# The second MLP product of a one-core decoder layer as seven block products in place of eight

**Trace summary.** How to read it: one execution, slowest core, us unless ns; L and a number is a source line. 1 busy time by engine, 2 the same in 40 slices (tenths; PEclk the granted TensorE clock), 3 DMA queues, 4 the chain that set the end, 5 groups by cost and what they waited for, 6 DMA issues and landing times.

```text
span 1289.1 us, 24241 instructions
## 1 busy us (share of the span) xinstructions
PE 1211.1 (94%) x10336; PEld 1135.0 (88%) x10336; DVE 514.8 (40%) x845; ACT 442.0 (34%) x713; POOL 517.0 (40%) x262
## 2 busy tenths in 40 slices
PE   7999979989999879999999878999999999999998
PEld 7998869988889878778887657999999999999997
DVE  4157644472435345565566554623222000222001
ACT  5332321114463114455444333334443111343111
POOL 3384441263137574322223451544434343434340
PEclk9999989989999989999999999999999999999999
DMA  5410111641138786411113593422222222222222
GB/s 202 150 66 34 62 38 49 147 131 66 50 100 199 195 200 148 127 50 66 50 50 131 184 335 104 146 86 99 82 98 83 98 81 98 82 98 81 99 83 81
DMA packets 47688, 139.51 MB, mean 108 GB/s; under 512 B 4471, under 2 KB 16091, under 8 KB 47211
## 3 DMA queue, kind: packets, MB, share of 16 engines
q1 hardware_dynamic: 37234, 100.50, 23.1%
q0 software_dynamic: 10368, 37.75, 10.9%
HBM read 129.98 MB, written 8.49 MB: 107 GB/s over the span
## 4 chain that ended last, share of the span: by engine, by line
PE 76%; DVE 9%; DMA 8%; POOL 2%; ACT 2%; issue 2%; SPq 0%; DVEq 0%; ACTq 0%
PE PS L618 46%; PE PS L851 9%; PE PS L663 7%; DMA M<-cache_cmp_kv,idx 6%; PE PS L719 2%; PE PS L986 1%; PE PS L1015 1%; DMA M<-cache_slc_kv,idx 1%; PE PS L999 1%; POOL WL L2197 1%; DVE xT L1666 1%; PE PS L1044 1%; PE PS L814 1%; DVE M L1706 1%; PE PS L643 1%
## 5 line engine op out<-in xcount | busy, mean ns | idle before, releaser
L2197 POOL TENSOR_TENSOR WL<-M,WH 128x1024 fp32r<-128x1024 f32 x159 | 394.8, 2489 | 665.1 <-ACT WH L1193 664.9
L1193 ACT CAST WH<-M 128x1024 fp32r<-128x1024 f32 x159 | 165.8, 1047 | 271.7 <-DMA M<-weights 271.7
L618 PE MATMUL PS<-hH,WH 128*128 128x260 f32 x1040 | 214.0, 287 | 4.7 <-DVE M L1634 3.6
L618 PE MATMUL PS<-hH,WL 128*128 128x260 f32 x1040 | 211.5, 285 | 0.0
L618 PE MATMUL PS<-hL,WH 128*128 128x260 f32 x1040 | 211.3, 285 | 0.0
L618 PEld LDWEIGHTS PS<-hH,WH 128*128 128x128 f32 x1040 | 162.9, 191 | 7.9 <-issue 7.5
L618 PEld LDWEIGHTS PS<-hL,WH 128*128 128x128 f32 x1040 | 162.3, 191 | 0.0
L618 PEld LDWEIGHTS PS<-hH,WL 128*128 128x128 f32 x1040 | 162.3, 191 | 0.0
L851 PE MATMUL PS<-hH,WH 128*128 128x260 f32 x384 | 112.8, 294 | 2.3 <-ACT tmp L1349 1.4
L851 PE MATMUL PS<-hL,WH 128*128 128x260 f32 x384 | 109.5, 285 | 0.0
L851 PE MATMUL PS<-hH,WL 128*128 128x260 f32 x384 | 109.1, 284 | 0.0
(11 more groups left out here) (384 smaller groups left out, 2190.9 us busy)
## 6 DMA issues: line engine op xcount, KB each, us to landing
M<-weights SPq DMA_DIRECT2D x159, 512.0 KB, 3.2
M<-cache_win_kv POOLq DMA_DIRECT2D x7, 512.0 KB, 6.1
spill<-xT SPq DMA_DIRECT2D x1, 2080.0 KB, 8.5
M<-spill SPq DMA_DIRECT2D x1, 2080.0 KB, 7.8
M<-x_prompt SPq DMA_DIRECT2D x4, 512.0 KB, 5.5
con<-tables SPq DMA_DIRECT2D x1, 1437.5 KB, 11.9
M<-state_gla SPq DMA_DIRECT2D x2, 512.0 KB, 6.6
M<-state_hgrn SPq DMA_DIRECT2D x2, 512.0 KB, 10.9
```

Of the source, the lines that this page charges most:

```text
L618: last = mm(PS[:, bank + h, 0:HALF], w[:, slot_of(n), k, :], x[:, HALF * h:HALF * h + HALF], start=(start and k == k0 and w is WH and x is ...
L1193: nc.scalar.copy(WH[:, at].rearrange("p k n -> p (k n)"), WR[:, at]).then_inc(sem("w_hi"), 1)
L2197: p.tensor_tensor(WL[:, at].rearrange("p k n -> p (k n)"), WR[:, at], WH[:, at].rearrange("p k n -> p (k n)"), ALU.subtract).then_inc(sem( ...
```

**Timings so far.**

| what | value |
|---|---|
| median of 3 runs | 1290.46 us (1289.88 to 1294.84) |
| span of the profiled execution | 1289.1 us |
| PE busy | 1211.1 us, 94% of the span, 10336 matmuls |
| weight loads (PEld) | 1135.0 us, 88% |
| DVE busy | 514.8 us, 40% |
| ACT busy | 442.0 us, 34% |
| POOL busy | 517.0 us, 40% |
| PE's share of the chain that ended last | 76% (DVE 9%, DMA 8%) |
| first and last matmul that reads `uH` (second MLP product) | starts at 998.8 us and 1278.4 us |
| mean granted TensorE clock | 0.979 of full speed |

**Computes.**

```python
u = jax.nn.relu(jnp.einsum('bld,df->blf', rms_norm(x, n2), w1))
x = x + jnp.einsum('blf,fd->bld', u * u, w2)
```

**Modification.** The second MLP product is computed block by block in a Strassen-type scheme. The 1024 hidden features of one quarter are split into even and odd tiles, the 520 tokens into two halves, and the output tiles are taken in pairs. For each of the 16 groups `g` (4 quarters x 4 pairs of output tiles) seven block products `x` stand where eight stood. A block product is 4 blocks of the contraction x 3 high/low products = 12 matmuls into one bank. Its left operand is a raw 128 x 512 piece of weights or a sum of such pieces (four sums, on DVE, `pair_sums`); its right operand is a raw half-tile of the squared hidden features or one of four sums of them (on DVE, `t_sums`). The operands' high and low parts are formed after the sums: high parts on ScalarE, low parts of weights on GpSimd except product 6, whose low part DVE forms (`low_of`). DVE adds each finished product into the output tiles that contain it (`outputs`); ScalarE copies the first product of each group out of PSUM (`SNAP`). A weight slot now holds two half-chunks, one for a block product. The MLP runs in four quarters, each 8 hidden tiles and 28 block products; the first hidden tile of the next quarter comes ahead of the products. The program is unrolled on all engines where loops stood. Weights on the host are reordered for it, with no arithmetic.

The diff, cut to its core:

```diff
+MLP = [("u", t) for t in range(9)]
+for _q in range(4):
+    MLP += [("p", 4 * _q + _p, _x) for _p in range(4) for _x in range(7)]
+    MLP += [("u", t) for t in range(8 * _q + 9, min(8 * _q + 17, 32))]
+MLP_AT = {job: j for j, job in enumerate(MLP)}
+
+HALF_SLOT, FREE, _holder, _next = [], [], {}, 0
+for _j, _job in enumerate(MLP):
+    _mine = [(_next + i) % 8 for i in range(2 if _job[0] == "u" else 1)]
+    HALF_SLOT.append(_mine[0])
+    FREE.append(max(_holder[h] + 1 if h in _holder else 0 for h in _mine))
+    for h in _mine:
+        _holder[h] = _j
+    _next += len(_mine)
+
+LOADED = [sum(slot_of(n) == HALF_SLOT[MLP_AT["u", t]] // 2 for n in range(N_MLP))
+          + sum(HALF_SLOT[MLP_AT["u", e]] == HALF_SLOT[MLP_AT["u", t]] for e in range(t)) for t in range(32)]
+
+BY_DVE = (6,)
...
-        uH, uL = parts("uH", 0, 16), parts("uL", 16 * T, 16)
+        seven = lambda ap: ap.rearrange("p (o k t) -> p o k t", o=7, k=4)
+        uH, uL = seven(place("uH", 0, 14 * T)), seven(place("uL", 14 * T, 14 * T))
...
-        US = TH
+        US = [con[:, 256 + T * i:256 + T * (i + 1)] for i in range(4)]
+        TB = [M[:, 28 * T + 2 * T * i:28 * T + 2 * T * (i + 1)].rearrange("p (o t) -> p o t", o=4) for i in range(2)]
+        PR = [F[:, 2048 * i:2048 * i + 2048].rearrange("p (o c) -> p o c", o=4) for i in range(2)]
+        SNAP = [TH[0][:, HALF * i:HALF * i + HALF] for i in range(2)]
+        PSUMS = [SPARE[:, 2048 * i:2048 * i + 2048].rearrange("p (o c) -> p o c", o=4) for i in range(2)]
...
+        LEFT = [("raw", 0), ("sum", 1), ("sum", 2), ("sum", 0), ("raw", 1), ("raw", 3), ("sum", 3)]
+        RIGHT = [0, 4, 5, 3, 1, 6, 2]
+        SUM_READY = {0: 1, 2: 2, 1: 3, 3: 4}
+
+        def left(g, x):
+
+            kind, at = LEFT[x]
+            return (PR if kind == "raw" else PSUMS)[g % 2][:, at]
+
+        def bank_of(g, x):
+
+            return (2 + 4 * (g % 2) + (0, 1, 3, 2, 0, 3, 2)[x]) % 8
...
-            with sp.Fori(0, 15) as i:
-                for v in range(4):
-                    reload(N_MLP + 4 + v, i * 4, i * 4)
+
+            def load_tile(t):
+
+                j = MLP_AT["u", t]
+                n, at = N_MLP + 16 * (t // 8) + t % 8, HALF_SLOT[j] // 2
+                sp.wait_ge(*slot_free(j))
+                sp.dma_start(WR[:, at:at + 1], weights[:, n:n + 1]).then_inc(sem(f"raw{at}"), 16)
+
+            def load_pair(g):
+
+                n = N_MLP + 16 * (g // 4) + 8 + 2 * (g % 4)
+                if g >= 2:
+                    sp.wait_ge(sem("w_lo"), N_MLP + LOWS[MLP_AT["p", g - 2, 5]])
+                    sp.wait_ge(sem("psum"), 4 * (g - 1))
+                sp.dma_start(PR[g % 2].rearrange("p (n o) c -> p n (o c)", n=2), weights[:, n:n + 2])\
+                    .then_inc(sem(f"pair{g % 2}"), 16)
+
...
+                if job[0] == "p" and job[2] == 0 and job[1] < 14:
+                    load_pair(job[1] + 2)
...
-            for hf in range(2):
-                with pe.Fori(1 - hf, 4) as i:
-                    for q in range(4):
-                        if hf:
-                            pe.wait_ge(sem("y_free"), 12)
-                        pe.wait_ge(sem("w_lo"), hf * 32 + i * 4 + N_MLP + q + 1)
-                        pe.wait_ge(sem("u_free"), hf * 16 + i * 4 + q + 1)
-                        fm_unit(N_MLP + q, 2 * q, hk)
-                with pe.Fori(0, 2) as e:
-                    for f in range(4):
-                        for kq in range(2):
-                            pe.wait_ge(sem("u_free"), hf * 16 + 20)
-                            pe.wait_ge(sem("w_lo"), hf * 32 + e * 8 + N_MLP + 16 + 2 * f + kq + 1)
-                            pe.wait_ge(sem("u_lo"), hf * 16 + 8 * kq + 12)
-                            if kq == 0:
-                                pe.wait_ge(sem("y_free"), hf * 8 + e * 4 + f + 1)
-                            fm_unit(N_MLP + 2 * f + kq, 2 * f,
-                                    lambda k: (uH[:, 8 * kq + k], uL[:, 8 * kq + k]),
-                                    start=(kq == 0), stop=(kq == 1))
...
+                if t >= 4:
+                    pe.wait_ge(sem("u_free"), t - 3)
+                if t >= 9 and t % 8 in (1, 2, 3, 4):
+                    g = 4 * ((t - 1) // 8) - (2 if t % 8 < 3 else 1)
+                    pe.wait_ge(sem("y_acc"), 6 * g + 6)
+                at = HALF_SLOT[j] // 2
+                for k in range(KT):
+                    if t == 0:
+                        pe.wait_ge(sem("n2_h"), k + 1)
+                    for w, x in ((WH, hH), (WH, hL), (WL, hH)):
+                        for h in range(2):
+                            last = mm(PS[:, 2 * (t % 4) + h, 0:HALF], w[:, at, k, :], x[:, k, HALF * h:HALF * h + HALF],
+                                      start=(k == 0 and w is WH and x is hH), stop=(k == KT - 1 and w is WL))
+                last.then_inc(sem("prod"), 1)
...
+            def product(g, x, k0=0, k1=4):
+
+                j = MLP_AT["p", g, x]
+                q = g // 4
+                if k0 == 0:
+                    if x in BY_DVE:
+                        pe.wait_ge(sem("low_dve"), g + 1)
+                    else:
+                        pe.wait_ge(sem("w_lo"), N_MLP + LOWS[j])
+                    if x == 0:
+                        if g >= 2:
+                            pe.wait_ge(sem("y_acc"), 6 * g - 6)
+                        if g % 4 < 2:
+                            pe.wait_ge(sem("u_free"), min(8 * q + 7 + 2 * (g % 4), 32))
+                    if x == 4:
+                        pe.wait_ge(sem("snap"), g + 1)
+                    if x >= 5:
+                        pe.wait_ge(sem("y_acc"), 6 * g + x - 2)
+                h = HALF_SLOT[j]
+                for k in range(k0, k1):
+                    if g % 4 == 0 and x < 2:
+                        pe.wait_ge(sem("ub_lo"), 12 * q + 3 * k + (3 if x else 1))
+                    for w, u in ((WH, uH), (WH, uL), (WL, uH)):
+                        last = mm(PS[:, bank_of(g, x), 0:HALF], w[:, h // 2, 4 * (h % 2) + k, :], u[:, RIGHT[x], k],
+                                  start=(k == 0 and w is WH and u is uH), stop=(k == 3 and w is WL))
+                if k1 == 4:
+                    last.then_inc(sem("prod"), 1)
+
+            for job in MLP:
+                if job[0] == "u":
+                    hidden_tile(job[1])
+                elif job[1] == 12 and job[2] in (1, 2, 3):
+                    if job[2] == 1:
+                        for x in (1, 2, 3):
+                            product(12, x, 0, 3)
+                    product(12, job[2], 3, 4)
+                else:
+                    product(job[1], job[2])
...
+            def upper_job(j):
+
+                job = MLP[j]
+                if job[0] == "u":
+                    at = HALF_SLOT[j] // 2
+                    act.wait_ge(sem(f"raw{at}"), 16 * LOADED[job[1]] + 16)
+                    nc.scalar.copy(WH[:, at].rearrange("p k n -> p (k n)"), WR[:, at]).then_inc(sem("w_hi"), 1)
+                else:
+                    _, g, x = job
+                    act.wait_ge(*slot_free(j))
+                    if LEFT[x][0] == "raw":
+                        act.wait_ge(sem(f"pair{g % 2}"), 16 * (g // 2) + 16)
+                    else:
+                        act.wait_ge(sem("psum"), 4 * g + SUM_READY[LEFT[x][1]])
+                    nc.scalar.copy(half_slot(WH, j), left(g, x)).then_inc(sem("w_hi"), 1)
...
+            for j, job in enumerate(MLP):
+                if job[0] == "u":
+                    t = job[1]
+                    act.wait_ge(sem("u_free"), t + 1)
+                    if t >= 4:
+                        act.wait_ge(sem("ub_lo"), 3 * (t // 2 - 1))
+                    f(US[t % 4], UR[t % 2], ACT.Square).then_inc(sem("u_sq"), 1)
+                    if t % 8 == 1:
+                        hidden_upper(t, "e")
+                    if t % 2 == 0 and t % 8:
+                        hidden_upper(t, "e")
+                    if t % 2:
+                        hidden_upper(t, "o")
+                        hidden_upper(t, "t")
+                elif job[2] == 0:
+                    g = job[1]
+                    act.wait_ge(*jobs_done(j))
+                    if g:
+                        act.wait_ge(sem("y_acc"), 6 * g - 4)
+                    nc.scalar.copy(SNAP[0], PS[:, bank_of(g, 0), 0:HALF]).then_inc(sem("snap"), 1)
+                for e in range(4, len(MLP)):
+                    if FREE[e] == j + 1:
+                        upper_job(e)
...
+            def pair_sums(g):
+
+                raw, out = PR[g % 2], PSUMS[g % 2]
+                dve.wait_ge(sem(f"pair{g % 2}"), 16 * (g // 2) + 16)
+                if g >= 2:
+                    dve.wait_ge(sem("w_lo"), N_MLP + LOWS[MLP_AT["p", g - 2, 3]])
+                    dve.wait_ge(sem("low_dve"), g - 1)
+                v.tensor_tensor(out[:, 0], raw[:, 2], raw[:, 3], ALU.add).then_inc(sem("psum"), 1)
```

(195 more changed lines are left out.)

**After the run.** New time over old: 1.0052, so slower.

The changed kernel takes 1300.85 us (median of 17 runs, 1294.64 to 1307.82); the kernel before, on the same chips, takes 1293.91 us (17 runs, 1289.39 to 1303.41). The ratio is 1.0052, with a 95% interval of 1.0034 to 1.007: it is slower by about 7 us, where 13 us less had been forecast. The profiled execution of after spans 1299.6 us.

The account below looks back on a forecast made before the run. TensorE was taken to bound the kernel: 1290.5 less 22.9 (matmuls) and 3.4 (old waits), plus 9 (waits in 12 groups) and 4 (quarter joins), gives 1277 us, between 1268 and 1289.

Parts of the forecast that it names:

- The saving: Second MLP product on TensorE: 192 of 1536 matmuls go, at 119.4 ns each, worth 22.9 us, all on the path.
- The joins of the quarters: Between quarters of the MLP: 4 us of added wait, above all at the last, with no hidden tile to cover it.
- the cost of a group on DVE: Sums, one low part and output additions on DVE: about 7.9 us of a 10.0 us group, at 0.70 us per some 512 elements.
- 0.5 to 1 us of wait on the 12 groups: At product 1 of groups following another in their quarter: TensorE waits, about 9 us in all.
- the forecast's chain: From product 4's addition through three sums, copy and low part to product 1: about 5 us, against 4.3 us of cover.
- The strongest way to the other side: DVE's small dependent operations bound each group at about 12 us: 32 us of waits, about 1296 us; no separate chance given.

**Why the prediction was wrong.**

The main cause of the measured time is a meeting on SBUF. In each group of seven products that follows another in its quarter, three DVE instructions have both inputs in SBUF and come while GpSimd is subtracting weights: the additions of products 0 and 1 into the outputs and the low part of product 6. They stand until a subtraction ends: 1517, 1610 and 1777 ns in the median, in place of 428, 971 and 691 with GpSimd's subtractions cut to 32 of their 512 columns. That is 2.8 us in a group, on the chain of DVE's instructions that feeds the next group. Such groups took 12.5 to 12.9 us for 84 matmuls that need 10.0, TensorE's weight loads waited 29.7 us in all, and that ate the 22.9 us of matmuls saved and the 4.0 us of old waits. With the additions alone reading from PSUM, in the same number, width and order, the kernel took 1279.43 us, faster than before (ratio 0.988, 0.9807 to 0.9953).

The Trainium skill, page "SBUF — State Buffer", section "Who interferes with whom", says that a DVE instruction with two SBUF inputs contends with a GpSimd instruction that reads SBUF, and that this contention is an exclusive lock, where the order of issue decides which of the two blocks. The trace agrees: the 260-wide addition from SBUF takes 1455 ns on the mean beside working subtractions and 428 ns without, it ends 0.29 us after the end of a subtraction whenever it began, and the addition of that width with an input in PSUM is not lengthened (426 ns).

Point by point:

- The saving held. The forecast took 192 matmuls of 119.4 ns off a full TensorE, 22.9 us; the profile has 10144 matmuls in place of 10336, and the stretch from the end of the MLP's norm to the end of the kernel adds up with it: the old stretch less 22.9 us, with the new waits of the weight loads in place of the old, comes to the measured one within 1.3 us in the changed kernel and 0.3 us in the kernel with GpSimd's subtractions cut to 32 columns.
- The joins of the quarters had been put at 4 us. Two waits are left there, both in the first group of the last quarter: 0.6 us for the last hidden tile's low parts, and about 1.5 us at product 5 (the wait told below). The term was too large.
- The step that failed is the cost of a group on DVE, "at 0.70 us for some 512 elements, about 7.9 us". It went by width alone and put the standing behind GpSimd at nothing. The price itself holds where GpSimd is out of the way: with its subtractions cut to 32 columns the twelve DVE lines of the products took 7.8 us a group. With GpSimd at work the same lines took 10.1 us (162.4 us for 16 groups), 2.4 us more on the mean.
- The path was cut too short as well. The forecast followed the chain from the sums through a copy and a low part to product 1, against 4.3 us of cover, and put "0.5 to 1 us of wait on the 12 groups" there, 9 us. These waits came, 9.0 us by the weight loads. What it put at nothing is a wait at product 5, which writes into the bank of product 2 and so stands until DVE has added product 2: 13 waits, 20.1 us, one of them at a join. That wait hangs on DVE's late additions; with the additions of products 0 and 1 reading from PSUM one of the 13 was left.
- The round behind it is longer than the forecast's chain: sums, ScalarE's six copies in a row, the low part of product 6 on DVE, the additions of products 0 to 4, and only then the next sums. Without any standing it is about 9.7 us by estimate (12.5 less 2.8), so it has almost no room against 10.0 us of matmuls. With the sums moved two products ahead and all else kept, the kernel took 1286.32 us and a group some 1.2 us less: the order has a share of its own, smaller than the hold, where two of the three instructions alone gave back 1.7 us.
- The strongest way to the other side, DVE as the bound at about 12 us a group and 1296 us, is close to what came, but for another reason: DVE was not full (10.1 of 12.5 us, with 2.4 us of that spent standing), it stood behind GpSimd and waited for ScalarE. A slower kernel had been given a chance of 0.05, which was too little.

What stays open: in the profiles the stretch from the end of the MLP's norm on is 4.1 us longer than before, and the medians differ by 6.9 us. The unchanged part ahead of it varied by 13 us between profiles of kernels that share it, so the rest can't be assigned.

**What to carry to other kernels.**

When work is moved to DVE beside a busy GpSimd, price each DVE instruction by where its inputs lie and by what GpSimd does at that moment, not by its width alone. An addition that can read its new operand from PSUM should do so; copying it to SBUF first frees a bank sooner but cost 1.0 us on the 260-wide addition here. And where engines with spare time in the mean are chained in a round, add up the whole round, through every queue it passes, and compare that with the bound engine's time.

**What the runs showed of the hardware.**

The hold goes both ways. GpSimd's subtractions of raw weights took 1642 ns on the mean beside the three DVE instructions, against 1303 ns for those of the sums, which ran mostly alone, and came back to 1474 ns once only one such DVE instruction was left. An instruction that stands also counts as busy: DVE's share in the profile, 55%, holds the time in which it stood. And the wait of a round moves when one partner does: with the additions fed from PSUM and the low part moved to GpSimd, the first weight sum went from 686 to 1204 ns.

TensorE's lost time is better read from the weight loads' waits than from those of the matmuls, whose records overlap: 29.7 us in the changed kernel and 1.4 us in the one with GpSimd's subtractions cut to 32 columns account for the time from the end of the MLP's norm on to 1.3 and 0.3 us, where the changed kernel's matmul waits (24.7 us) fall short by a further 5 us. The same sum comes within 1 us in three of the other kernels; in the one where only the low part of product 6 moved to GpSimd it is 3.2 us short.
